# Taking the banded attention's values from PSUM with VectorE in place of ScalarE

**Trace summary.** One profiled execution on the slowest core, in us unless ns is written; L12 is line 12 of the kernel. 1 busy time (PEld: TensorE's weight loads), 2 busy tenths in 40 slices (PEclk: granted clock), 3 DMA queues, 4 the chain that ended last, 5 costly groups with the idle time before them and its releaser, 6 DMA issues.

```text
span 1527.2 us, 24584 instructions
## 1 busy us (share of the span) xinstructions
PE 1481.0 (97%) x9608; PEld 1024.3 (67%) x9608; DVE 774.3 (51%) x1670; ACT 572.4 (37%) x1323; POOL 96.3 (6%) x152
## 2 busy tenths in 40 slices
PE   7999999999999999999999999999999999998996
PEld 4575786577567577665588866678655455557985
DVE  3134565422222321432577855345668466776776
ACT  0134365533332422443202443122343763664034
POOL 0000000000000000000000000300031221111000
PEclk9999999999999999999999999999999999999998
DMA  9300020240421421501234621222121200101553
GB/s 378 118 28 15 15 108 23 86 164 28 175 87 64 155 73 63 210 15 39 100 126 155 211 79 50 81 60 73 49 69 53 111 24 5 42 28 50 156 172 121
DMA packets 72032, 139.74 MB, mean 91 GB/s; under 512 B 6656, under 2 KB 44588, under 8 KB 70572
## 3 DMA queue, kind: packets, MB, share of 16 engines
q1 hardware_dynamic: 66604, 135.55, 25.9%
q10 hardware_dynamic: 5312, 2.62, 0.6%
HBM read 125.43 MB, written 12.71 MB: 90 GB/s over the span
## 4 chain that ended last, share of the span: by engine, by line
PE 88%; DVE 6%; DMA 2%; ACT 2%; issue 1%; SPq 0%; DVEq 0%; ACTq 0%
PE mixed L1521 14%; PE proj L1521 12%; PE mixed L1471 5%; PE proj L1508 5%; PE turned L1666 5%; PE mixed L1505 5%; PE mixed L1576 5%; PE turned L1648 4%; PE proj L1576 4%; PE scores L1471 4%; PE proj L1505 3%; PE scores L1626 3%; PE scores L1629 2%; PE proj L1471 1%; PE scores L1521 1%; PE scores L1799 1%
## 5 line engine op out<-in xcount | busy, mean ns | idle before, releaser
L1521 PE MATMUL mixed<-hT,weights 128*128 128x512 f32 (+1 forms) x560 | 207.6, 519 | 0.2
L1521 PE MATMUL proj<-hT,weights 128*128 128x512 f32 (+1 forms) x480 | 187.2, 538 | 2.0 <-DMA weights<-in_weights 1.7
L1521 PEld LDWEIGHTS mixed<-hT,weights 128*128 128x128 f32 x560 | 103.4, 191 | 79.2 <-issue 73.1
L1521 PEld LDWEIGHTS proj<-hT,weights 128*128 128x128 f32 x480 | 88.1, 190 | 77.1 <-issue 70.8
L2488 ACT ACTIVATE work<-turned 128x512 f32<-128x512 f32 (+2 forms) x136 | 72.7, 535 | 144.8 <-PE turned L1648 108.9
L2184 DVE TENSOR_TENSOR yT<-turned,work 128x128 f32<-128x128 f32 x72 | 21.0, 292 | 158.1 <-PE turned L1666 154.6
L2488 ACT ACTIVATE work<-work,stat 128x640 f32<-128x640 f32 (+8 forms) x98 | 74.0, 755 | 30.7 <-DVE stat L2155 28.5
L1508 PE MATMUL proj<-weights,hT 128*128 128x128 f32 x672 | 77.8, 275 | 0.2 <-ACT kvV L2488 0.2
L1508 PEld LDWEIGHTS proj<-weights,hT 128*128 128x128 f32 x672 | 76.4, 192 | 0.5 <-ACT kvV L2488 0.4
L1648 PEld LDWEIGHTS turned<-consts,work 128*128 128x128 f32 (+3 forms) x448 | 49.1, 139 | 36.4 <-issue 22.1
L1505 PE MATMUL mixed<-weights,hT 128*128 128x256 f32 x320 | 72.0, 380 | 0.0
(11 more groups left out here) (394 smaller groups left out, 2778.8 us busy)
## 6 DMA issues: line engine op xcount, KB each, us to landing
weights<-in_weights SPq DMA_DIRECT2D x130, 512.0 KB, 4.2
tables<-in_bias SPq DMA_DIRECT2D x8, 1281.0 KB, 6.9
pair<-in_weights SPq DMA_DIRECT2D x20, 512.0 KB, 6.5
hT<-in_xT SPq DMA_DIRECT2D x8, 640.0 KB, 16.0
yT<-in_weights SPq DMA_DIRECT2D x8, 512.0 KB, 9.0
work<-in_xT SPq DMA_DIRECT2D x16, 256.0 KB, 2.7
x1T<-yT SPq DMA_DIRECT2D x8, 512.0 KB, 4.0
work<-rows SPq DMA_DIRECT2D x32, 128.0 KB, 3.3
```

The source lines that it names most:

```text
L1521: last = nc.tensor.matmul(PJ[BANK_OF[u]][:, 0:n], weights[:, w % WBUFS, k, :], src[:, k, t0:t0 + n], start=(k == 0), stop=(k == KT - 1))
```

**Starting point.**

| | us |
|---|---|
| median of three runs | 1530.75 |
| lowest and highest run | 1529.42, 1531.55 |
| the profiled execution | 1529.01 |
| its span, first to last instruction | 1527.2 |
| TensorE busy | 1481.0 |
| VectorE busy | 774.3 |
| ScalarE busy | 572.4 |
| POOL busy | 96.3 |
| mean granted TensorE clock (1 is full speed) | 0.994 |

**Computes.**

```python
def swa_attn(q, k, v, kc, vc, sink):
    ...
    return (jnp.einsum('bkgqs,bksd->bkgqd', p[..., :span], v_w)
            + jnp.einsum('bkgqc,bkcd->bkgqd', p[..., span:span + n_ctx], vc))
```

**Change tried.** The eviction of `vv` moves from ScalarE's queue to VectorE's, at the same places of the schedule, with the same source, destination, waits and signals. ScalarE's branch for it goes. What waits for `proj_free` and `filled` of these chunks now waits for VectorE's counter.

```diff
@@ VectorE, s_mm @@
                 ps = PJ[BANK_OF[u]][:, 0:n]
-                if dest == "vt":
+                if dest == "vv":
+                    dve.wait_ge(*at(("proj", u)))
+                    dve.wait_ge(*at(("sum", 0, LAST)))
+                    link(V.tensor_copy(kvV[:, t0 // P:(t0 + n) // P, :], ps.rearrange("p (t n) -> p t n", n=P)),
+                         ("proj_free", u), *([("filled", "sw", 0, "vv")] if t0 + n == T else []))
+                elif dest == "vt":
                     dve.wait_ge(*at(("proj", u)))
@@ ScalarE, s_mm @@
-                if dest == "vt":
+                if dest in ("vv", "vt"):
                     return
                 act.wait_ge(*at(("proj", u)))
...
-                elif dest == "vv":
-                    act.wait_ge(*at(("sum", 0, LAST)))
-                    run(kvV[:, t0 // P:(t0 + n) // P, :], ps.rearrange("p (t n) -> p t n", n=P), ACT.Copy,
-                        [("proj_free", u)] + ([("filled", "sw", 0, "vv")] if t0 + n == T else []))
```

**Outcome.** New time over old: 1.0025, so close to no change.

The change makes the kernel a little slower. In 18 runs of each kernel the median was 1532.71 us with the change and 1529.11 us before; the ratio is 1.0025, with a 95% interval from 1.0015 to 1.0035, which is 2.3 to 5.4 us. Two later sets of runs of the same change gave 1.0026 (1.0012 to 1.0041) and 1.0034 (1.0020 to 1.0048). The profiled execution of the changed kernel has a span of 1532.9 us, 5.7 more than before. How much of that belongs to the change is told further down.

The account below looks back on a forecast made before the run. TensorE, busy 97% of the span, was taken to bound the kernel. The three evictions' 0 + 1.90 + 0.72 = 2.62 us, added to the median 1530.75, gave 1533.37 us, range 1530.9 to 1535.4.

Parts of the forecast that it names:

- Eviction 1: Copy of the 256-column chunk near 1013 us: fits VectorE's 4.25 us idle gap, TensorE never sees it, cost nothing.
- Eviction 2: Copy of the chunk at 256, near 1063 us: waits behind step 9's multiplications in VectorE's queue, TensorE resumes 1.90 us later.
- the bounds of 1.24 and 2.56: Range for the second copy's stall: 1.24 us if POOL ran elsewhere, 2.56 if the copy itself were stretched.
- Eviction 3: Copy of the last chunk: runs ahead of L2230, pushes VectorE's step 8 back, 0.72 us in full on the chain.
- The two stops: TensorE's waits for the last chunk's copy: 0.22 us for the bank, some 0.5 more ahead of step 8's transposes.
- Carried to the end: Behind 1080 us the delay stays unchanged; from 1090 us every instruction is later by one constant, 2.6 us.
- Rival 1: The last chunk's 0.72 us fall into slack and cost nothing; +1.90, 1532.65 us; chance 0.13.
- rival 3: ScalarE, freed of 1.58 us of work, gives a gain, at most to 1529.17 us; chance 0.03.
- Rival 2: The 2.06 us stall at 1063.4 us drops TensorE's clock, losing 1.70 us more: 4.32 us, 1535.07 us; chance 0.10.
- the one before L1541 that held: A 1.8 us TensorE wait in the earlier trace, after which the clock stayed at 1.00; taken as the nearer precedent.
- the signs that the prediction named for being wrong: Second copy starting before 1064 us; granted clock under 1.00 between 1063 and 1075 us; late shift shrinking towards the end.
- no measurable difference: Outcome given chance 0.62, against slower 0.36 and faster 0.02; about 0.2%, 3.06 us, counts as no change.

Follow-up runs that it names:

- e3: The change with VectorE's second copy put ahead of step 7's output and the third ahead of step 8's state update; ratio 0.9993 against the kernel before.
- e5: The change with VectorE's second copy ahead of step 9's multiplications, the third ahead of step 8's state update; ratio 0.9998 against the kernel before.
- ScalarE's long stalls: The kernel before with ScalarE copying the second chunk seven times instead of once; ratios 1.0040 and 1.0049 against the kernel before.
- e1: The change with only the first and third evictions on VectorE, the second back on ScalarE; ratio 1.0004 against the kernel before.
- filled twins: Unread matmuls on TensorE in the stall: four added to the change, ratio 1.0022; nine added to the kernel with seven ScalarE copies, 1.0038.

**Why the prediction was right, and what it missed.**

*Eviction 1 costs nothing:* right. In the changed kernel's profile the copy ran at 1015.36 in VectorE's gap, and nobody waited for it.

*Eviction 2, 1.90 us behind step 9's multiplications:* right in place and size. The added wait was 1.98 us (2.14 less 0.16) in one profile and 1.68 in another. The spread is for the most part that of one instruction, the addition beside POOL (1.35 us before, 1.43 and 1.12 here), inside the bounds of 1.24 and 2.56 that were drawn for it. e3 and e5 show that the place decides.

*Eviction 3, 0.72 us on the chain through VectorE and ScalarE:* right, 0.73 and 0.72 in the two timelines. The two stops by which TensorE pays it were told as 0.22 for the bank and some 0.5 ahead of the transposes; they came out as 0.32 and 0.40 (2.22 - 1.90 and 2.62 - 2.22). The 0.30 us that the prediction calls TensorE's wait at L1848 is the row of the weight loads (PEld); that row's wait grew to 0.63, by 0.33 and not by some 0.5.

*Carried to the end:* nearly. In the changed kernel's profile the row of L1666 that stood at 1397.17 us stands at 1403.05, 5.88 later, where the transposes of step 8 were 6.12 later. Slack is not the reason. In the kernel before, that row waits 0.37 us for VectorE; in the profile of every kernel with a copy on VectorE the wait is gone, also in e3, where TensorE was not late, and with ScalarE's long stalls it stays 0.37, although TensorE was 4 us late and more. Why VectorE's part matters there was not found out.

*Rival 1* (the third eviction absorbed) fell with the timelines, that of e1 above all, *rival 3* (a gain from a freer ScalarE) with e3, where ScalarE is just as free.

*Rival 2 is where the prediction was too light.* It was argued as one of two outcomes, with a chance of 0.10 and a price of 1.70 us. The price was right (1.62 us of shift, 1.70 by the slices), the kind was wrong: it is a term of the sum with a frequency. A stall of 2 us lets the clock fall in some executions and not in others. Of the five profiles with a wait of 1.8 to 2.1 us two show the fall (2.14 and 2.03 us) and three do not (1.84, 1.79 and 2.04); the mean clocks ask for about one fall more per execution (1.8 over 1.62), give or take a half. The step that failed is the sentence that the stall is nearer to the one before L1541 that held: whether a wait holds is no property of its length alone. The trace of the kernel before had the counterexample, ahead of the stretch in which the prediction looked: near 971 us the clock falls behind a single wait of 1.43 us (L1857):

```profile
969.30 0.58 PE L1857 MATMUL mixed<-consts,yT 64*128 64x64 f32 x6 [1.43 <-ACT yT L2488]
...
971.00:972.00 1.00, 1.00 (x2) 0.33 (x1) 0.00 (x0) 0.00 (x0) 0.00 (x0) 0.52 0.79 164
972.00:973.00 1.00, 1.00 (x2) 0.00 (x0) 0.00 (x0) 0.00 (x0) 0.00 (x0) 0.50 1.34 276
```

Two of the signs that the prediction named for being wrong did show, the clock under 1.00 at 1068 us and the shift that shrinks towards the end. With half to all of 1.6 us added, the forecast would have been 3.4 to 4.2 us, on the other side of the 0.2% that were called no difference; "no measurable difference" should not have had 0.62.

Predicted were 1533.4 us against the median 1530.75 of three runs; 1532.71 came out, against a median of 1529.11 in 18 runs, since the first three lay high. That the forecast time comes within 0.7 us is in part luck: the start was 1.64 us too high and the cost 1.0 us too low.

Not settled: how often the clock falls at 2 us, since only one execution of each set was profiled, and why one wait of 2.0 us was followed by a fall and another not. Falls stand at other places as well, in most of the profiles: up to 1500 us two in the profile of the kernel before, and two, four and two in those of the change, besides the one at 1068 us. So a single profile does not give the frequency, and that the lower mean clock of the change comes from falls behind the stall is argued from the stalled kernels and their filled twins, not seen run by run.

The Trainium skill, page "TensorE: Matmul & The Clock Gate", Part 1, says that what the hardware watches is free-running and does not start with the kernel, so that the same kernel differs from run to run. The traces agree so far as falls come and go where the program is the same. Behind the wait of 1.43 us near 971 us, long before the evictions, the change has a fall in its first profile (first fence) and none in its last (second fence):

```profile
971.02 0.59 PE L1857 MATMUL mixed<-consts,yT 64*128 64x64 f32 x6 [1.43 <-ACT yT L2493]
...
973.00:974.00 1.00, 1.00 (x2) 0.34 (x1) 0.00 (x0) 0.00 (x0) 0.00 (x0) 0.50 1.44 297
```

```profile
971.06 0.58 PE L1857 MATMUL mixed<-consts,yT 64*128 64x64 f32 x6 [1.43 <-ACT yT L2493]
...
973.00:974.00 1.00, 1.00 (x5) 0.24 (x4) 0.00 (x0) 0.00 (x0) 0.00 (x0) 1.00 1.39 287
```

All 14 profiles have this wait, of 1.42 to 1.44 us, and seven of them the fall.

**What to carry to other kernels.**

An eviction that moves to another engine starts when that engine's queue reaches it; count what stands ahead of it there, not how long the copy takes, and put it into the queue where the engine would wait for the tile. A chain of waits that runs through two helping engines makes even a copy of 0.7 us on one of them cost in full. And price a stall of TensorE of about 2 us with more than its length: a share of the runs pays for it again with a lower clock. Work put into the stall kept the clock here, but the time it would win was not shown.

**What the runs showed of the hardware.**

A wait of TensorE of 2.0 to 2.1 us between dense matmuls was followed by a granted clock of 0.50 for some 3.4 us in two profiles out of three, one of 1.8 us in none of two, one of 3.9 us in two of two, one of 0.7 or 0.8 us in none of two. Length alone sets no limit: behind another wait, of 1.43 us, the clock fell in seven profiles of 14. In the scatter of this kernel's runs the granted clock explains most: 1527.39 us at a mean of 0.997, 1532.87 at 0.993, for the same program.

An addition of two SBUF operands on VectorE takes 0.69 us alone and 1.08 to 1.43 us while POOL works on a tensor (L2345; alone in e3, where POOL was done). A row of VectorE that reads PSUM beside the same POOL instruction keeps its 0.69. In e5, with the product at L2344 reading PSUM and the addition at L2345 not:

```profile
1063.76 1.27 POOL L2842 TENSOR_TENSOR work<-work,weights 128x512 f32<-128x512 f32 x1
1063.78 0.69 DVE L2344 TENSOR_TENSOR work<-scores,rstat 128x512 f32<-128x512 f32 x1
1064.50 1.08 DVE L2345 TENSOR_TENSOR work<-work,yT 128x512 f32<-128x512 f32 x1
```

The cost of a place in VectorE's queue therefore depends on POOL, although POOL touches none of these tiles.
